# Block inverse in two recurrences: transpose computed by a second set of matmuls instead of VectorE transposes

## What was changed

X and XT move into one tile XX, with the transpose beside X for each head, in two buffers by the parity of the task. `pe_z` now makes Z and Z transposed (16 matmuls for a group instead of 8, at levels 1 to 4; the last level makes only the transpose, as before), and one `update` of twice the width (512 elements for each partition instead of 256) subtracts both. `flip` is gone. The first X was a VectorE transpose of XT; it is now eye minus a product of M with the unit matrix on TensorE (`pe_first`, 8 matmuls for a group, placed behind the right-hand side or the state product of chunk t-2). M has one buffer instead of two: `mask` of a level waits for `pe_y` of the level before, where it waited for that of two levels before, and the first mask of a task waits for the last `pe_y` of the task before.

```diff
@@ -743,28 +743,27 @@
 class Inverse:
 
 
-
-
-
     def __init__(self, k, st, name, bank):
         self.k, self.bank = k, bank
-        self.X, self.XT = k.sb(name + "_X", [P, 8, 64], st), k.sb(name + "_XT", [P, 2, 8, 64], st)
-        self.M, self.Y = k.sb(name + "_M", [P, 2, 8, 64], st), k.sb(name + "_Y", [P, 8, 64], st)
-        self.masked, self.first, self.y_ready, self.y_copied, self.z_ready, self.updated, self.flipped = (
-            k.sig("inv_" + x) for x in ("masked", "first", "y_ready", "y_copied", "z_ready", "updated", "flipped"))
+        self.XX = k.sb(name + "_XX", [P, 2, 8, 2, 64], st)
+        self.M, self.Y = k.sb(name + "_M", [P, 8, 64], st), k.sb(name + "_Y", [P, 8, 64], st)
+        self.masked, self.first, self.turned, self.y_ready, self.y_copied, self.z_ready, self.updated = (
+            k.sig("inv_" + x) for x in ("masked", "first", "turned", "y_ready", "y_copied", "z_ready", "updated"))
 
     def mask(self, pool, n, lv, g, lt, lower):
         k, hs = self.k, slice(4 * g, 4 * g + 4)
-        if lv == 2:
+        if lv == 0:
+            if n:
+                pool.wait_ge(self.y_ready.sem, self.y_ready.at(10 * (n - 1) + 9 + g))
+        elif lv == 1:
+            pool.wait_ge(self.turned.sem, self.turned.at(2 * n + g + 1))
             pool.wait_ge(self.first.sem, self.first.at(4 * n + 2 * g + 1))
-        elif lv > 2:
-            pool.wait_ge(self.y_ready.sem, self.y_ready.at(10 * n + 2 * (lv - 3) + g + 1))
-        elif n:
-            pool.wait_ge(self.y_ready.sem, self.y_ready.at(10 * (n - 1) + 2 * (lv + 3) + g + 1))
+        else:
+            pool.wait_ge(self.y_ready.sem, self.y_ready.at(10 * n + 2 * (lv - 2) + g + 1))
         a = CONST["lv64_b" if lower else "lv64_f"][0] + lv * 64
         for half in (slice(0, 64), slice(64, P)):
             m = k.const[half, a:a + 64].unsqueeze(1).broadcast_to([64, 4, 64])
-            ins = pool.tensor_tensor(self.M[half, lv % 2, hs, :], lt[half, :, half], m, ALU.mult)
+            ins = pool.tensor_tensor(self.M[half, hs, :], lt[half, :, half], m, ALU.mult)
         ins.then_inc(self.masked.sem, self.masked.up())
 
     def quads(self, pe, out, left, right):
@@ -773,37 +772,34 @@
                 mm = pe.matmul(out(h, half), left(h, half), right(h, half), start=True, stop=True)
         return mm
 
+    def pe_first(self, pe, n, g):
+        k = self.k
+        pe.wait_ge(self.masked.sem, self.masked.at(12 * n + g + 1))
+        if n:
+            pe.wait_ge(self.updated.sem, self.updated.at(10 * (n - 1) + 9 + g))
+        self.quads(pe, lambda h, p: k.ps[p, self.bank + 2 + g, h * 64:(h + 1) * 64], lambda h, p: self.M[p, 4 * g + h, :],
+                   lambda h, p: k.c("eye64")[p]).then_inc(self.turned.sem, self.turned.up())
+
     def pe_y(self, pe, n, lv, g):
-        k = self.k
+        k, XX = self.k, self.XX[:, n % 2]
         pe.wait_ge(self.masked.sem, self.masked.at(12 * n + 2 * lv + g + 1))
         if lv == 1:
             pe.wait_ge(self.first.sem, self.first.at(4 * n + 2 * g + 2))
         else:
             pe.wait_ge(self.updated.sem, self.updated.at(10 * n + 2 * (lv - 2) + g + 1))
-        self.quads(pe, lambda h, p: k.ps[p, self.bank + g, h * 64:(h + 1) * 64], lambda h, p: self.M[p, lv % 2, 4 * g + h, :],
-                   lambda h, p: self.X[p, 4 * g + h, :]).then_inc(self.y_ready.sem, self.y_ready.up())
+        self.quads(pe, lambda h, p: k.ps[p, self.bank + g, h * 64:(h + 1) * 64], lambda h, p: self.M[p, 4 * g + h, :],
+                   lambda h, p: XX[p, 4 * g + h, 0, :]).then_inc(self.y_ready.sem, self.y_ready.up())
 
     def pe_z(self, pe, n, lv, g):
-        k = self.k
+        k, XX = self.k, self.XX[:, n % 2]
         pe.wait_ge(self.y_copied.sem, self.y_copied.at(10 * n + 2 * (lv - 1) + g + 1))
-        if lv > 1:
-            pe.wait_ge(self.flipped.sem, self.flipped.at(8 * n + 2 * (lv - 2) + g + 1))
-        elif n:
-            pe.wait_ge(self.updated.sem, self.updated.at(10 * (n - 1) + 9 + g))
-
-        def out(h, p):
-            return k.ps[p, self.bank + 2 + g, h * 64:(h + 1) * 64]
-
-        def turned(h, p):
-            return self.XT[p, n % 2, 4 * g + h, :]
-
-        def y(h, p):
-            return self.Y[p, 4 * g + h, :]
+
+        def out(i):
+            return lambda h, p: k.ps[p, self.bank + 2 + g, (2 * h + i) * 64:(2 * h + i + 1) * 64]
         if lv < FAST - 1:
-            mm = self.quads(pe, out, turned, y)
-        else:
-            mm = self.quads(pe, out, y, turned)
-        mm.then_inc(self.z_ready.sem, self.z_ready.up())
+            self.quads(pe, out(0), lambda h, p: XX[p, 4 * g + h, 1, :], lambda h, p: self.Y[p, 4 * g + h, :])
+        self.quads(pe, out(1), lambda h, p: self.Y[p, 4 * g + h, :],
+                   lambda h, p: XX[p, 4 * g + h, 1, :]).then_inc(self.z_ready.sem, self.z_ready.up())
 
     def copy_y(self, act, n, lv, g):
         act.wait_ge(self.y_ready.sem, self.y_ready.at(10 * n + 2 * (lv - 1) + g + 1))
@@ -811,26 +807,22 @@
             self.y_copied.sem, self.y_copied.up())
 
     def dve_first(self, dve, n, g):
-        k, X, XT = self.k, self.X[:, 4 * g:4 * g + 4, :], self.XT[:, n % 2, 4 * g:4 * g + 4, :]
+        k, XX, hs = self.k, self.XX[:, n % 2], slice(4 * g, 4 * g + 4)
         eye = k.c("eye64").unsqueeze(1).broadcast_to([P, 4, 64])
         dve.wait_ge(self.masked.sem, self.masked.at(12 * n + g + 1))
-        dve.tensor_tensor(XT, eye, self.M[:, 0, 4 * g:4 * g + 4, :], ALU.subtract).then_inc(self.first.sem, self.first.up())
-        dve.wait_ge(self.first.sem, self.first.last)
-        dve.transpose(X.rearrange("p h t -> p (h t)"), XT.rearrange("p h t -> p (h t)")).then_inc(
-            self.first.sem, self.first.up())
+        dve.tensor_tensor(XX[:, hs, 1, :], eye, self.M[:, hs, :], ALU.subtract).then_inc(self.first.sem, self.first.up())
+        dve.wait_ge(self.turned.sem, self.turned.at(2 * n + g + 1))
+        dve.tensor_tensor(XX[:, hs, 0, :], eye, k.ps[:, self.bank + 2 + g, 0:256].rearrange("p (h t) -> p h t", t=64),
+                          ALU.subtract).then_inc(self.first.sem, self.first.up())
 
     def update(self, dve, n, lv, g):
         k, hs = self.k, slice(4 * g, 4 * g + 4)
         dve.wait_ge(self.z_ready.sem, self.z_ready.at(10 * n + 2 * (lv - 1) + g + 1))
-        z = k.ps[:, self.bank + 2 + g, 0:256].rearrange("p (h t) -> p h t", t=64)
-        x = self.X[:, hs, :] if lv < FAST - 1 else self.XT[:, n % 2, hs, :]
+        z = k.ps[:, self.bank + 2 + g, :].rearrange("p (h i t) -> p h i t", i=2, t=64)
+        x = self.XX[:, n % 2, hs]
+        if lv == FAST - 1:
+            x, z = x[:, :, 1, :], z[:, :, 1, :]
         dve.tensor_tensor(x, x, z, ALU.subtract).then_inc(self.updated.sem, self.updated.up())
-
-    def flip(self, dve, n, lv, g):
-        X, XT = self.X[:, 4 * g:4 * g + 4, :], self.XT[:, n % 2, 4 * g:4 * g + 4, :]
-        dve.wait_ge(self.updated.sem, self.updated.at(10 * n + 2 * (lv - 1) + g + 1))
-        dve.transpose(XT.rearrange("p h t -> p (h t)"), X.rearrange("p h t -> p (h t)")).then_inc(
-            self.flipped.sem, self.flipped.up())
 
 
 TASKS = [("f", 0), ("b", 3), ("f", 1), ("b", 2), ("f", 2), ("b", 1), ("f", 3), ("b", 0)]
@@ -954,7 +946,7 @@
                     pe.wait_ge(r_done.sem, r_done.at(i + 1))
                     pe.wait_ge(inv.updated.sem, inv.updated.at(10 * i + 10))
                     for h in range(RH):
-                        mm = pe.matmul(k.ps[F, 6, h * HD:(h + 1) * HD], inv.XT[F, i % 2, h, :], w_sb[F, h % 2, h // 2, :], start=True, stop=True)
+                        mm = pe.matmul(k.ps[F, 6, h * HD:(h + 1) * HD], inv.XX[F, i % 2, h, 1, :], w_sb[F, h % 2, h // 2, :], start=True, stop=True)
                     mm.then_inc(u1_ready.sem, u1_ready.up())
 
                 def cross(i):
@@ -974,7 +966,7 @@
                         keep_busy(k, pe, 3, 4)
                     pe.wait_ge(c_done.sem, c_done.at(i + 1))
                     for h in range(RH):
-                        mm = pe.matmul(k.ps[G, 6, h * HD:(h + 1) * HD], inv.XT[G, i % 2, h, :], w_sb[G, h % 2, h // 2, :], start=True, stop=True)
+                        mm = pe.matmul(k.ps[G, 6, h * HD:(h + 1) * HD], inv.XX[G, i % 2, h, 1, :], w_sb[G, h % 2, h // 2, :], start=True, stop=True)
                     mm.then_inc(u2_ready.sem, u2_ready.up())
 
                 def state(i):
@@ -1018,6 +1010,9 @@
                     C, S, R = t < N, 1 <= t <= N, t >= 2
                     if R:
                         rhs(t - 2)
+                    if S:
+                        inv.pe_first(pe, t - 1, 0)
+                        inv.pe_first(pe, t - 1, 1)
                     if R:
                         first_half(t - 2)
                     if C:
@@ -1234,9 +1229,6 @@
                         if S:
                             inv.update(dve, t - 1, lv, 0)
                             inv.update(dve, t - 1, lv, 1)
-                            if lv < FAST - 1:
-                                inv.flip(dve, t - 1, lv, 0)
```

(8 more changed lines are left out.)

## The program it belongs to

```python
def rwkv_step(S, inp):
    r_t, w_t, k_t, v_t, kk_t, a_t = inp
    sa = jnp.einsum('dbhij,dbhj->dbhi', S, -kk_t)
    S = (S * w_t[..., None, :] + sa[..., :, None] * (kk_t * a_t)[..., None, :]
         + v_t[..., :, None] * k_t[..., None, :])
    y = jnp.einsum('dbhij,dbhj->dbhi', S, r_t)
    return S, y
...
def gdn_branch(z_lat, z_ctx, rows, with_ctx_out, conv_w, a_log, dt_bias, norm_g):
    sh_c, fw_c, bw_c, gate_c = gdn_prep(z_ctx, conv_w, a_log, dt_bias, 1, z_ctx.shape[1])
    s0 = jnp.zeros((z_ctx.shape[0], GDN_H, GDN_D, GDN_D), F32)
    o_c, s_f, s_b = bidir_scan(gdn_chunk_scan, sh_c, fw_c, bw_c, s0, s0)
    sh_l, fw_l, bw_l, gate_l = gdn_prep(z_lat, conv_w, a_log, dt_bias, rows, GRID_W)
    o_l, _, _ = bidir_scan(gdn_chunk_scan, sh_l, fw_l, bw_l, s_f, s_b)
    out_lat = gated_head_norm(o_l, gate_l, norm_g).astype(z_lat.dtype)
```

## Baseline

| | |
|---|---|
| time, median of 3 runs | 2200.05 us (2197.27 to 2202.03) |
| profiled execution, its own time | 2197.27 us |
| its span | 2195.2 us |
| TensorE busy, matmuls (PE) / weight loads (PEld) | 2009.1 us (92%) / 1540.9 us (70%) |
| VectorE (DVE) / ScalarE (ACT) / GpSimd (POOL) busy | 1090.6 (50%) / 667.1 (30%) / 398.2 us (18%) |

### One profiled run, no edit

The page is one execution under the profiler, slowest core; times in us unless marked ns, Lnnn a source line. Parts: engine busy times, 40 slices in busy tenths (PEclk is TensorE's granted clock), DMA queues, the critical chain, the costliest instruction groups (busy, mean ns, idle before and its releaser), DMA issues. The chain is left out here.

```text
span 2195.2 us, 36198 instructions
## 1 busy us (share of the span) xinstructions
PE 2009.1 (92%) x14924; PEld 1540.9 (70%) x14924; DVE 1090.6 (50%) x1818; ACT 667.1 (30%) x1191; POOL 398.2 (18%) x485
## 2 busy tenths in 40 slices
PE   6999889998999968978799999998888899999997
PEld 4776677787878853322477877567788777888886
DVE  6565455455376851101267653466766675332333
ACT  4555333332233222211246432103111133312321
POOL 1000275655200001111000000005435201100100
PEclk9999999899999989999899999999999999999999
DMA  5221000000066679999732122240000042333331
GB/s 193 81 81 65 29 2 2 2 2 2 31 237 232 222 271 372 412 413 410 315 142 67 58 68 93 86 154 2 2 2 2 20 174 68 96 98 94 96 96 48
DMA packets 73960, 265.66 MB, mean 121 GB/s; under 512 B 10966, under 2 KB 11478, under 8 KB 72784
## 3 DMA queue, kind: packets, MB, share of 16 engines
q1 hardware_dynamic: 60848, 225.94, 28.5%
q10 hardware_dynamic: 7488, 25.95, 3.4%
q0 software_dynamic: 5472, 11.59, 1.4%
HBM read 254.82 MB, written 17.30 MB: 124 GB/s over the span
## 5 line engine op out<-in xcount | busy, mean ns | idle before, releaser
L207 DVE TENSOR_TENSOR weights_lo<-ring,weights_hi 128x1024 fp32r<-128x1024 f32 x162 | 200.3, 1237 | 175.9 <-ACT weights_hi L203 175.9
L203 ACT CAST weights_hi<-ring 128x1024 fp32r<-128x1024 f32 x162 | 169.1, 1045 | 296.2 <-PE ps L226 277.3
L767 POOL TENSOR_TENSOR gdn_M<-xT,const 64x256 f32<-64x256 f32 x144 | 107.7, 748 | 417.7 <-DVE xT L3307 384.5
L225 PE MATMUL ps<-wide_b_round,weights_hi 128*128 128x512 f32 (+1 forms) x448 | 165.8, 370 | 0.0
L232 PE MATMUL ps<-const 128*128 128x128 f32 x1028 | 146.7, 294 | 4.8 <-PEq L2905 2.4
L224 PE MATMUL ps<-wide_a_round,weights_hi 128*128 128x512 f32 x344 | 144.2, 419 | 4.0 <-DVE wide_b_round L647 3.7
L232 PEld LDWEIGHTS ps<-const 128*128 128x128 f32 x1028 | 131.7, 203 | 11.1 <-issue 7.5
L226 PE MATMUL ps<-wide_a_round,weights_lo 128*128 128x512 f32 x344 | 136.8, 398 | 0.0
L224 PE MATMUL ps<-wide_b_round,weights_hi 128*128 128x512 f32 (+1 forms) x360 | 131.1, 364 | 2.0 <-DVE wide_a_round L3698 2.0
L226 PE MATMUL ps<-wide_b_round,weights_lo 128*128 128x512 f32 (+1 forms) x360 | 130.3, 362 | 0.0
L224 PE MATMUL ps<-mlp_hi,weights_hi 128*128 128x512 f32 x320 | 125.7, 393 | 4.1 <-DVE mlp_lo L3648 4.1
(11 more groups left out here) (593 smaller groups left out, 4048.3 us busy)
## 6 DMA issues: line engine op xcount, KB each, us to landing
ring<-stream_in SPq DMA_DIRECT2D x210, 512.0 KB, 3.6
moe_ring<-stream_in SPq DMA_DIRECT2D x112, 512.0 KB, 15.0
w_mod<-w_mod_in ACTq DMA_DIRECT2D x40, 512.0 KB, 5.1
wide_b<-stream_in SPq DMA_DIRECT2D x32, 512.0 KB, 14.1
xT<-w_mod_in SPq DMA_DIRECT2D x16, 512.0 KB, 4.1
na_rel<-rel_in POOLq DMA_DIRECT2D x4, 640.0 KB, 5.9
mod_acc<-mod_part ACTq DMA_DIRECT2D x5, 512.0 KB, 6.0
ring<-mod_acc SPq DMA_DIRECT2D x1, 2560.0 KB, 18.6
```

The costliest lines, as they stand in the source:

```text
L203: act.copy(self.hi[:, i % self.n, :], w).then_inc(self.cast.sem, self.cast.up())
L207: eng.tensor_tensor(self.lo[:, i % self.n, :], self.unit(i)[0], self.hi[:, i % self.n, :], ALU.subtract).then_inc(self.k.used, 1)
L225: pe.matmul(out, left[0], right[1], start=False, stop=False, **kw)
L767: ins = pool.tensor_tensor(self.M[half, lv % 2, hs, :], lt[half, :, half], m, ALU.mult)
```

## Measured

The edit cost 1.4% of the run time.

The kernel after takes 2232.36 us (median, 2230.53 to 2233.91) against 2201.04 us before: a ratio of 1.0144, 95% interval 1.0127 to 1.0162, or 31 us more. The profiled execution of after took 2239.43 us, 7 us above the median, so its stages are read for their shares and not to the last microsecond.

A forecast was written before the change was run, and what follows sets the result against it. The prediction took TensorE to bound both recurrence stages. Added products of 70 us, less 10 us and 17 us hidden, plus 4 us of mask waits, gave 47 us more: 2246 us, range 2218 to 2275.

The forecast's parts named there:

- the second product: Z made again, transposed, at four levels of 14 tasks: TensorE sets of 1.0 us, 56 us, less 17 us hidden.
- the masks: With one buffer of M, masks start behind the previous level's Y product; TensorE waits 0.3 us a task at level 2, 4 us.
- longer products of one group: On TensorE they cover the copies and updates of the other group, perhaps 0.3 us a level, 17 us hidden.
- the first turn: Set of 16 matmuls a task at 1.0 us, falling into TensorE's 0.69 us wait for the negated right-hand side; 10 us hidden.
- the removed transposes and the wide update: VectorE gains about 0.3 us a level; the transpose stood off the path, the wider update stands on it.
- The other side: Rival: VectorE's queue paces the iterations, added products vanish in waits, 0.3 us a level comes off, about 2183 us; faster 0.08.

## Afterwards

### Why the time came out 31 us higher, and where the prediction was off

The forecast was 2246 us, 47 us more; measured were 31 us more, inside the range. TensorE does bound both recurrences, and its added products are the cause of the loss. The sum was half as large again as the measurement, because it had no term for the clock; two smaller misses, of the second product (39 us forecast, 35.5 measured) and of the masks (4 and 9 us), nearly cancel, which is luck.

**The main cause: the second product.** At four levels of 14 tasks the change makes Z a second time, transposed, 16 matmuls of about 1.0 us together. Put alone into the kernel before, these products cost 35.5 us (ratio 1.0161, interval 1.0139 to 1.0183); taken out of the change, they gave back 35.4 us. The forecast had 56 us for them, less 17 us that longer products of one group hide for the other: 39 us, close. At the same granted clock, 0.970, it is closer still: two executions with the products added took 2241.83 and 2241.90 us, two of the kernel before beside them 2201.41 and 2202.30 us, 40 us less.

The Trainium skill, "TensorE: Matmul & The Clock Gate", section "Wait — 56ns, not 53.3ns?", says that small matmuls never start closer together than about 25 ns. In this trace only the mean agrees: the 32 records of a set start in turn 6 to 7 and 51 to 52 ns apart, 30 ns in the mean.

**The step that failed: the first turn.** The forecast counted the first turn, the 16 matmuls that make the first X, as 14 us of work of which a wait of TensorE for the negated right-hand side, 0.69 us a task, hides 10: a loss of 4 us. (The trace has that wait seven times, 4.8 us in sum, in the first recurrence alone, and not in all 14 tasks.) In fact such a set, put at this place in the kernel before and read by nobody, made that kernel 12 us faster (ratio 0.9946, interval 0.9922 to 0.997), and the changed kernel without its first turn was not faster but took 1.0168 of before. From 4 us of loss to 12 us of gain are 16 us, as much as lies between 47 and 31. The gain came with TensorE's clock: at the same granted clock, 0.971, an execution of the kernel before took 2199.82 us and one with the place filled 2198.88 us. So the set itself cost next to nothing, and it was faster where the clock was higher. In one iteration of the kernel before, the trace reads (windows of 2 us, the granted clock last but two; then PE's timeline):

```profile
386.00:388.00 2.00, 2.00 (x20) 1.86 (x16) 1.12 (x3) 0.31 (x1) 1.92 (x5) 1.00 0.03 8
388.00:390.00 2.00, 1.31 (x16) 1.26 (x16) 0.00 (x0) 0.60 (x1) 1.92 (x2) 0.78 0.00 0
390.00:392.00 2.00, 2.00 (x8) 1.61 (x7) 0.00 (x0) 1.55 (x2) 1.81 (x3) 0.50 0.00 0
392.00:394.00 2.00, 2.00 (x5) 1.12 (x4) 0.00 (x0) 0.32 (x1) 1.78 (x3) 0.50 0.00 0
394.00:396.00 2.00, 2.00 (x39) 1.96 (x39) 0.23 (x2) 1.59 (x5) 1.80 (x2) 0.51 0.00 0
396.00:398.00 2.00, 1.98 (x54) 1.84 (x51) 1.16 (x3) 1.75 (x7) 1.81 (x4) 1.00 0.00 0
```

```profile
388.74 1.66 PE L957 MATMUL ps<-rw_w,rw_XT 64*64 64x64 f32 x16 [0.69 <-ACT rw_w L1094]
390.33 3.78 PE L898 MATMUL ps<-const,rw_lw 128*128 128x256 f32 x8
```

TensorE was busy through the first of these windows, then waited 0.69 us for the negated right-hand side. Some 0.4 us behind that wait the clock fell from 1.00 to 0.50, from 2.4 to 1.2 GHz, and stayed there for some 7 us. The eight decay products took 3.78 us, against 1.99 us in an iteration of after at full clock. The wait itself was in the forecast; that the clock may fall beside it was not. The Trainium skill, "TensorE: Matmul & The Clock Gate", section "Part 1: The HAM clock gate (the "warmup" mystery)", says that the throttled state is the default and activity releases it, with these two levels; the windows here show both levels, and activity that a kernel did not need did raise the mean.

That this wait makes the clock fall is not shown. Of its seven occurrences three have a fall within 1 us behind them, at one the clock had fallen 2 us before, and at three it stayed at 1.00.

By its median over the executions, the mean granted clock tells the kernels with a set of matmuls at this place (0.973 to 0.979) from those without (0.965 to 0.970); single executions overlap:

| kernel | set at the head of the iteration | granted clock | ratio to before |
|---|---|---|---|
| before (on two chips) | no | 0.960 to 0.972 | 1 |
| before, second product added | no | 0.969 to 0.970 | 1.0161 |
| before, one buffer of M | no | 0.967 to 0.971 | 1.0007 |
| after without first turn | no | 0.965 to 0.970 | 1.0168 |
| before, place filled | yes | 0.968 to 0.978 | 0.9946 |
| after, two buffers of M | yes | 0.971 to 0.975 | 1.0104 |
| after without second product | yes | 0.973 to 0.978 | 0.9983 |
| after | yes | 0.976 to 0.980 | 1.0144 |

In the profiled executions, one for each kernel, the difference stands in the second recurrence: a granted clock of 0.94 to 0.99 without the set, 0.98 to 1.00 with it. The first recurrence, where the wait of 0.69 us is, ran at 0.95 to 0.97 without and at 0.95 to 0.99 with it.

What the clock is worth can be estimated from executions of one program: before with the place filled took 2188.17 us at 0.978 and 2204.84 us at 0.968, some 17 us for 0.01; the kernel before beside it took 2199.82 us at 0.971 and 2212.76 us at 0.961, some 13 us. After, with a median of 0.979, stands about 0.01 above before. By this estimate the clock gave back some 13 to 17 us, and the change costs 44 to 48 us at equal clock, where the forecast had 47. That is an estimate; shown is that the set alone raised the mean clock and cut 12 us.

**The masks cost more than forecast.** The forecast had 4 us for TensorE's waits on the single buffer of M. With two buffers (and X kept once, to make room) the changed kernel's ratio was 1.0104 (1.008 to 1.0128) instead of 1.0144 (1.0127 to 1.0162), about 9 us less, and TensorE's waits for masks fell from 16.1 to 2.4 us in the two stages. The mechanism was as forecast, the size was not: behind GpSimd's key work the Y product of level 2 waits 0.9 us for its mask, seven times in the first recurrence, where 0.3 us a task was forecast. The kernel before with one buffer was no slower (ratio 1.0007, interval 0.9994 to 1.002). In the first recurrence the waits arise beside the first turn, behind which GpSimd has to start its masks of level 1: TensorE's waits for masks there are 9.9 us in the changed kernel and 1.6 us without its first turn. In the second they are no shorter without it (9.7 us against 6.2).

**What adds up.** Second product 35.5 us, first turn -12 us (measured alone), masks 9 us: 32 us, of 31 measured. By the intervals of the three the sum is good to some 10 us. Within that, next to nothing is left for the removed transposes and the wide update together, as the forecast had it; VectorE has 7 us less work in the two stages. These two were not run by themselves.

**The other side** that the prediction named, that VectorE's queue paces the iterations, the added products vanish in waits and the time falls to 2183 us, did not come: the second product alone cost 35.5 us. Without it the changed kernel came to 0.9983 of before, and the first turn accounts for more than that.

What stays open is what lets the clock fall in a given execution, and by which wait the set prevents it. With the place filled the wait of 0.69 us is gone, yet in that kernel's profiled execution the clock fell three times in the first recurrence just ahead of the filled place, for some 10 us each time.

### What to carry to other kernels

A product that gives the transpose a second time costs most of its time where TensorE's list is the bound, even if it frees another engine: price it against the stage's busiest engine. Here 56 us of products, by the forecast's 1.0 us a set, cost 35.5 us, some third less. Compare the granted clock of both kernels over several executions before a gain or loss is put down to work, and where it falls in a stage that TensorE bounds, try matmuls that nobody reads. When one buffer is saved, look at what now waits for its release together with the other changes, as the same saving cost nothing measurable before this change and about 9 us within it.

### What the runs showed that was not expected

Sixteen unread matmuls a task made the kernel 0.54% faster (interval 0.3% to 0.8%), as its mean granted clock rose from a median of 0.9665 to 0.975. And executions of one program spread by 17 us, nearly in the order of their granted clock.
